# A later first weight panel, and a last chunk read out of its bank

**Trace summary.** One profiled execution on the slowest core, in us unless ns is written; L12 is line 12 of the kernel. 1 busy time (PEld: TensorE's weight loads), 2 busy tenths in 40 slices (PEclk: granted clock), 3 DMA queues, 4 the chain that ended last, 5 costly groups with the idle time before them and its releaser, 6 DMA issues.

```text
span 1308.6 us, 25543 instructions
## 1 busy us (share of the span) xinstructions
PE 1283.6 (98%) x10270; PEld 1199.9 (92%) x10270; DVE 754.9 (58%) x1392; ACT 552.9 (42%) x963; POOL 201.1 (15%) x268
## 2 busy tenths in 40 slices
PE   7999999999999999999999999999999999999997
PEld 5789877788889999999999999999999999999997
DVE  3544331686555876466456743667678764754753
ACT  3433331555344446146146322324454561641753
POOL 4300063881322000000000300002220000000000
PEclk9999999999999999999999999999999999999999
DMA  9987787215564424436434322213223232231321
GB/s 338 385 283 245 231 294 259 98 65 190 198 229 158 161 65 167 156 129 233 154 129 151 95 94 65 69 65 97 87 75 113 65 130 64 97 130 33 116 79 69
DMA packets 124673, 191.78 MB, mean 147 GB/s; under 512 B 5820, under 2 KB 100553, under 8 KB 121492
## 3 DMA queue, kind: packets, MB, share of 16 engines
q1 hardware_dynamic: 107844, 118.63, 27.8%
q0 software_dynamic: 16720, 71.64, 15.0%
HBM read 185.63 MB, written 4.62 MB: 145 GB/s over the span
## 4 chain that ended last, share of the span: by engine, by line
PE 92%; DMA 3%; DVE 2%; issue 1%; ACT 1%; POOL 1%; POOLq 0%; SPq 0%; DVEq 0%; ACTq 0%
PE gemm L1978 60%; PE gemm L2446 19%; PE gemm L2136 2%; PE aux_ps L2014 2%; DMA ada_first<-in_w_ada 1%; PE stat_ps L2148 1%; PE aux_ps L2184 1%; PE gemm L2408 1%; PE stat_ps L2326 1%; DMA ada_w<-in_w_ada 1%; DMA v_third<-in_cache_v 1%; PE gemm L2285 1%; ACT P L1024 1%; PE aux_ps L2064 0%; PE aux_ps L2124 0%
## 5 line engine op out<-in xcount | busy, mean ns | idle before, releaser
L1978 PE MATMUL gemm<-hid_split,w_hi 128*128 128x272 f32 x2240 | 374.0, 289 | 0.0
L1978 PEld LDWEIGHTS gemm<-hid_split,w_hi 128*128 128x128 f32 x2240 | 316.4, 188 | 3.5 <-issue 3.4
L1978 PE MATMUL gemm<-h_split,w_hi 128*128 128x272 f32 (+1 forms) x1792 | 312.2, 296 | 2.7 <-DVE h_split L1267 1.8
L1978 PEld LDWEIGHTS gemm<-h_split,w_hi 128*128 128x128 f32 x1792 | 254.6, 189 | 26.2 <-issue 22.6
L1978 PE MATMUL gemm<-hid_split,w_lo 128*128 128x272 f32 x1120 | 231.4, 288 | 0.0
L690 ACT ACTIVATE w_hi<-raw_panels 128x1024 fp32r<-128x1024 f32 x136 | 141.9, 1053 | 185.1 <-PE gemm L1978 182.0
L1210 DVE TENSOR_TENSOR w_lo<-raw_panels,w_hi 128x1024 fp32r<-128x1024 f32 x136 | 166.5, 1229 | 86.2 <-ACT w_hi L690 86.0
L1978 PE MATMUL gemm<-h_split,w_lo 128*128 128x272 f32 (+1 forms) x896 | 186.4, 289 | 0.0
L1978 PEld LDWEIGHTS gemm<-hid_split,w_lo 128*128 128x128 f32 x1120 | 175.6, 188 | 0.0
L2446 PE MATMUL gemm<-act_t,w_hi 128*128 128x272 f32 x768 | 146.3, 287 | 0.0
L1978 PEld LDWEIGHTS gemm<-h_split,w_lo 128*128 128x128 f32 x896 | 141.6, 188 | 0.0
(11 more groups left out here) (356 smaller groups left out, 1678.0 us busy)
## 6 DMA issues: line engine op xcount, KB each, us to landing
raw_panels<-in_w_ff SPq DMA_DIRECT2D x64, 1024.0 KB, 5.3
ada_w<-in_w_ada POOLq DMA_DIRECT2D x36, 1024.0 KB, 6.9
kv_ring<-in_cache_k SPq DMA_DIRECT2D x64, 256.0 KB, 3.8
raw_panels<-in_w_in_ab SPq DMA_DIRECT2D x12, 1024.0 KB, 8.4
kv_ring<-in_cache_v POOLq DMA_DIRECT2D x36, 256.0 KB, 4.2
raw_panels<-in_w_in_c SPq DMA_DIRECT2D x8, 1024.0 KB, 5.4
v_third<-in_cache_v POOLq DMA_DIRECT2D x28, 256.0 KB, 4.9
ada_first<-in_w_ada POOLq DMA_DIRECT2D x8, 512.0 KB, 10.0
```

What stands on the lines that cost most here:

```text
L1978: ins = mm(G[slot][:, 512 - T0W * (1 - half):512 + (T0W + rows) * half], w[:, s, k, :], rhs(k, part, T0W * half, T0W + rows * half), start ...
```

**Starting point.**

| what | value |
|---|---|
| median of 3 runs | 1309.48 us (1308.53 to 1311.17) |
| profiled execution, its time / its span | 1310.3 us / 1308.6 us |
| TensorE matmul, weight load | 1283.6 us (98%), 1199.9 us (92%) |
| VectorE, ScalarE, GpSimd busy | 754.9, 552.9, 201.1 us |
| HBM read, written | 185.63 MB, 4.62 MB |
| DMA over the span | 147 GB/s in the mean |

**Reference program.**

```python
sh1, sc1, g1, sh2, sc2, g2 = split(silu(c) @ w_ada[layer] + b_ada[layer], 6)   # adaptive norm
h = rms_norm(x, norm_g[layer, 0]) * (1 + sc1) + sh1
q, k, v, bg, cg, xin = split(h @ w_in_ab, ...)       # first projection, 1024 x 3072
... attention, short convolution, gated MLP, two feed-forward blocks ...
x = x + g2 * (square(relu(h @ w_ff1)) @ w_ff2)       # last block
y = rms_norm(x, g_final)                             # final norm, the output
```

**Change tried.** Three things. SyncE issues the first panel only when the first four of the eight `ada_first` transfers have landed (`ada0_in[1]` at 32). For the last chunk (number 9) ScalarE's two copies out of the bank are dropped; VectorE multiplies by `g_final` straight from the bank (`gain_turned`), behind the sum of squares instead of ahead of it. And the store of row tile 3 is issued by ScalarE, which scales that tile, instead of SyncE.

```diff
@@ SyncE, the start
             sp.wait_ge(x_head, 32)
+            sp.wait_ge(ada0_in[1], 32)
             load_panel(0, 0, panel["in_ab"][:, :, 0:256], wait=False)
             sp.dma_start(pages_ix[:, :], a["page_order"]).then_inc(ix_in, 16)
             sp.wait_ge(ada0_in[5], 32)
@@ SyncE, the stores
-            for tt in range(4):
-                sp.wait_ge(fin["ya"], 1) if tt == 3 else sp.wait_ge(fin["y"], tt + 1)
+            for tt in range(3):
+                sp.wait_ge(fin["y"], tt + 1)
                 sp.dma_start(out["y_prompt"][0, 128 * tt:128 * tt + 128, :], y_all[:, tt, :]).then_inc(y_out, 16)
@@ ScalarE, token_chunk(n)
-                if ps != 0:
-                    A(y_all[0:32, 4, cols], VB[n % 2][0:32, 1, 0:128], ACT.Copy)
-                A(y_all[:, t0:t1, cols], VB[n % 2][:, 0, 128 * t0:128 * t1].rearrange("p (t n) -> p t n", n=128),
-                  ACT.Copy).then_inc(fin["cp"], 1)
+                if n < len(LAST) - 1:
+                    if ps != 0:
+                        A(y_all[0:32, 4, cols], VB[n % 2][0:32, 1, 0:128], ACT.Copy)
+                    A(y_all[:, t0:t1, cols], VB[n % 2][:, 0, 128 * t0:128 * t1].rearrange("p (t n) -> p t n", n=128),
+                      ACT.Copy).then_inc(fin["cp"], 1)
@@ ScalarE, the end
                 A(y_all[:, 3, :], y_all[:, 3, :], ACT.Copy, scale=fin_r[:, 2, 3:4]).then_inc(fin["ya"], 1)
+                act.wait_ge(fin["ya"], 1)
+                act.dma_start(out["y_prompt"][0, 384:512, :], y_all[:, 3, :]).then_inc(y_out, 16)
@@ VectorE, a new function, and the end
+            def gain_turned(n):
+                c, ps = LAST[n]
+                cols = slice(128 * c, 128 * c + 128)
+                t0, t1 = (2, 4)
+                dve.wait_ge(fin["sq"], n + 1)
+                V.tensor_tensor(y_all[0:32, 4, cols], VB[n % 2][0:32, 1, 0:128], gf_row[0:32, cols], ALU.mult)
+                V.tensor_tensor(y_all[:, t0:t1, cols], VB[n % 2][:, 0, 128 * t0:128 * t1].rearrange("p (t n) -> p t n", n=128),
+                                gf_row[:, cols].unsqueeze(1).broadcast_to([128, t1 - t0, 128]), ALU.mult).then_inc(fin["gm"], 1)
-                gain(9)
                 last_sum(1)
+                gain_turned(9)
                 last_scale(2, 1)
                 last_scale(4, 1)
```

**Forecast.** TensorE, 98% busy, was taken to bound the kernel, so only its idle stretches at the two ends could move. About 0.4 us at the start and 0.5 at the end: 1309.5 less 0.9 gives 1308.6 us, range 1306.6 to 1310.4.

**Outcome.** Slower: a run takes 0.63% more time than it did.

| | before | after |
|---|---|---|
| median | 1309.47 us (1308.07 to 1311.17, 5 runs) | 1317.2 us (1316.29 to 1318.92, 5 runs) |
| span of the profiled execution | 1308.6 us | 1315.5 us |
| its own time | 1310.3 us | 1317.2 us |

The ratio is 1.0063 (95% interval 1.0052 to 1.0073): 7.7 us slower.

The account below looks back on a forecast made before the run.

Parts of the forecast that it names:

- What bounds the start: Before the first product: TensorE waits for the last first adaptive-norm transfer; holding the panel back lands it 0 to 1.5 us earlier.
- How long the panel takes: First panel's load: lands near 26 us if it takes 10.0 us, near 30 if 13.7; wanted near 28.
- The other side: At the start: first panel takes 15.9 us, lands near 32, ScalarE waits 3.5 us, time 1312.5 us; chance of slower 0.06.
- The end: Last chunk and stores: squares begin 0.44 us sooner, the last store's earlier leaving adds at most 0.2; about 0.5 us off.

**Why the prediction was wrong.**

The kernel got 7.7 us slower, where about 0.9 us faster was forecast. The main cause is the new wait ahead of the first weight panel: it sends the panel out into a stream of other weights, where it takes 18.65 us to land instead of 10.0, and the first product of the first projection comes 6.0 us later. With that wait alone, and nothing else changed, the kernel took 1317.55 us (ratio 1.0056); with everything but the wait it took 1309.66 us (ratio 1.0001).

- **What bounds the start.** The prediction saw that TensorE waited for the last of the first adaptive-norm weights, that the panel's 1 MB ran ahead of them, and that holding it back would bring them forward. That was right, and undersized: 0 to 1.5 us was forecast, and it was 2 to 3.4 us (ScalarE copied the product of these weights out at 24.98 us in the changed kernel and at 24.88 with the wait alone, and at 28.24 and 27.07 in two kernels without the wait).
- **How long the panel takes: the step that failed.** The prediction put its issue near 16 us and its landing near 26 us with the 10.0 us of its early issue, or near 30 with the 13.7 us of the second panel, and called that about in time. It went out at 17.32 us, took 18.65 us and landed at 35.97. ScalarE, which splits the panel before it does anything else for the first product, waited 10.63 us for it, and the first product came at 40.24 instead of 34.20 us. A part of this is ScalarE's order: from the landing to the first product 4.3 us passed, in which it split both halves of the panel and only then scaled and rounded the activations, whose input from VectorE had been ready at 28.5 us. Whether doing that ahead of the split would save time was not tried.
- **Why it takes so long.** The time of a landing was carried over from another moment. At 7.1 us none of GpSimd's transfers was flowing, and from 11 to 17 us in the old kernel the panel's queue still got 0.75 of 2.27 MB, a third. At 17.3 us, with 2.7 of the 8 MB of adaptive-norm weights moved, 14 of their 16 transfers had been issued, and from 20 to 31 us the panel got 0.81 of 4.17 MB, a fifth: 74 GB/s of the 379. Two runs show that it is the stream beside it. With GpSimd's second 4 MB held until the panel was there, it landed in 9.50 us and ScalarE waited 0.18 us (the kernel still took 1318.39 us, as the second panel then took 18.48 us). With half of the panel in a second queue it landed in 14.5 us, and the kernel took 1312.2 us. What exactly sets the share between the queues stays open: the second queue was expected to bring the landing to 9 to 12 us and didn't, and with the second 4 MB held the panel's share was already a third while the rest of the first 4 MB was flowing.
- **The clock.** The prediction left it out. The panel's lateness kept TensorE idle for 11.3 us, and most of its first products then ran at a granted 0.50: up to the second adaptive-norm weights 24 of them took 5.36 us instead of 4.18. Between these two executions that is the other 1.2 us of the 7.2 us that the start lost. It isn't shown that the wait costs it. In the kernel with the end's edits alone, which has no such wait, the same 24 products took 5.44 us, and the granted clock was 0.73 from 35 to 40 us. With 94 more transposes to keep TensorE busy they took 4.77 us, but the transposes ran out 2.3 us early. Clock and all, TensorE came to the second adaptive-norm weights at 38.38 and 37.92 us without the wait, and at 45.60 and 45.01 with it: 6.6 to 7.7 us later.
- **The other side.** The strongest way to a slower kernel was named, a panel landing late and ScalarE waiting for it, with 15.9 us, a landing at 32 us and 1312.5 us. The mechanism was this one and the size too small: it let the split begin 3.5 us late, and it began 7.5 us late (at 35.99 instead of 28.52 us), because the panel took 18.65 us and went out 1.3 us later than assumed.
- **The end.** 0.5 us was forecast and nothing came. The squares and the scaling did move up, by about 0.4 us, and the last store went out 0.63 us sooner after the last turn. But with ScalarE's store beside SyncE's, that last store landed 4.3 us after its issue instead of 3.6, and from the last turn to the end of the span it was 7.87 us instead of 7.78. In the old kernel the last three stores moved at 401 to 410 GB/s from 1305 to 1307 us; with two queues the rate fell to between 221 and 328 GB/s in their last 2 us. That the second queue is what slows them is what the kernels with it (4.2 to 4.3 us in five) and without (3.6 us in two) suggest; it wasn't isolated from the earlier release.

**What to carry to other kernels.**

A landing time belongs to the moment of its issue: before a transfer is moved, look up what is queued and flowing at the new moment, and take the time from a transfer that was issued into the same stream. Where the transfer engines are full, a wait that lets one transfer go first makes another one late. See to it that the late one is not what an engine needs first, when that engine does its work in order. A store or a copy saved at the end counts only if the last transfer lands sooner, so read the landing, not the issue.

**What the runs showed of the hardware.**

The same 1 MB panel, in packets of 1 KB, took 10.0, 9.50, 14.5 and 18.65 us to land, depending on what ran beside it and in how many queues it was issued; the transfer engines moved about 330 to 380 GB/s in the stretches of these loads. Cutting it over two queues raised its part from 0.81 to 1.04 MB in 11 us, and not to the double. TensorE's granted clock can fall after a short idle time: in one execution it was 1.00 in the 2.2 us in which TensorE stood still after 13 us of transposes, and 0.55 in the 3.8 us of work that followed.
